# Forget sums copied into the key tile by two four-row transfers in place of eight one-row transfers

**Profiler page.** How to read it: one execution, slowest core, us unless ns; L and a number is a source line. 1 busy time by engine, 2 the same in 40 slices (tenths; PEclk the granted TensorE clock), 3 DMA queues, 4 the chain that set the end, 5 groups by cost and what they waited for, 6 DMA issues and landing times.

```text
span 1436.5 us, 27569 instructions
## 1 busy us (share of the span) xinstructions
PE 1339.4 (93%) x11264; PEld 1275.4 (89%) x11264; DVE 909.4 (63%) x1469; ACT 791.4 (55%) x1458; POOL 503.0 (35%) x517
## 2 busy tenths in 40 slices
PE   0689999999999899999789999999998999999997
PEld 0589888888999799999778999999997899999997
DVE  1898476485447578676585448767678435876754
ACT  1255535455564476555567567646467646754643
POOL 0199999687023014022015021404042402140403
PEclk9999989999999999999899999999999999999999
DMA  9356644332355436554323324655553343555551
GB/s 386 116 197 235 220 158 138 133 126 97 98 179 193 132 125 188 187 189 160 121 76 102 132 90 156 203 170 174 161 174 104 106 125 115 168 181 176 176 155 52
DMA packets 63981, 221.91 MB, mean 154 GB/s; under 512 B 8400, under 2 KB 10480, under 8 KB 62832
## 3 DMA queue, kind: packets, MB, share of 16 engines
q1 hardware_dynamic: 63856, 220.15, 47.0%
HBM read 219.06 MB, written 1.05 MB: 153 GB/s over the span
## 4 chain that ended last, share of the span: by engine, by line
PE 78%; POOL 7%; DVE 7%; ACT 3%; DMA 2%; SPq 1%; issue 1%; DVEq 0%; ACTq 0%; POOLq 0%
PE bank L1354 76%; POOL w_ada_late L2577 4%; DVE arena L2128 3%; POOL arena L2579 2%; DVE weights_lo L2120 2%; PE bank L1357 2%; DMA raw_weights<-in_weights 1%; ACT arena L1708 1%; ACT weights_hi L1714 1%; SPq L1306 1%; SPq L1337 1%; ACT residual L1708 0%; POOL arena L2620 0%; POOL arena L2575 0%; DMA w_ada_late<-in_w_late 0%
## 5 line engine op out<-in xcount | busy, mean ns | idle before, releaser
L2120 DVE TENSOR_TENSOR weights_lo<-raw_weights,weights_hi 128x1024 fp32r<-128x1024 f32 (+1 forms) x367 | 457.3, 1249 | 301.1 <-ACT weights_hi L1714 300.5
L1714 ACT CAST weights_hi<-raw_weights 128x1024 fp32r<-128x1024 f32 (+1 forms) x367 | 379.9, 1037 | 434.8 <-PE bank L1354 411.0
L1354 PE MATMUL bank<-hin_hi,weights_hi 128*128 128x256 f32 (+1 forms) x1832 | 542.7, 296 | 16.7 <-POOL hin_lo L2553 11.0
L1354 PE MATMUL bank<-hin_lo,weights_hi 128*128 128x256 f32 (+1 forms) x1832 | 528.6, 289 | 0.0
L1354 PE MATMUL bank<-hin_hi,weights_lo 128*128 128x256 f32 (+1 forms) x1832 | 528.1, 288 | 0.0
L1354 PEld LDWEIGHTS bank<-hin_hi,weights_hi 128*128 128x128 f32 x1832 | 353.6, 193 | 27.3 <-issue 17.0
L1354 PEld LDWEIGHTS bank<-hin_lo,weights_hi 128*128 128x128 f32 x1832 | 352.5, 192 | 2.2 <-issue 1.5
L1354 PEld LDWEIGHTS bank<-hin_hi,weights_lo 128*128 128x128 f32 x1832 | 353.1, 193 | 0.0
L1354 PE MATMUL bank<-u_hi,weights_hi 128*128 128x272 f32 (+1 forms) x1056 | 312.6, 296 | 0.2
L1354 PE MATMUL bank<-u_hi,weights_lo 128*128 128x272 f32 (+1 forms) x1056 | 302.9, 287 | 0.0
L1354 PE MATMUL bank<-u_lo,weights_hi 128*128 128x272 f32 (+1 forms) x1056 | 302.7, 287 | 0.0
(11 more groups left out here) (125 smaller groups left out, 1110.2 us busy)
## 6 DMA issues: line engine op xcount, KB each, us to landing
raw_weights<-in_weights SPq DMA_DIRECT2D x343, 512.0 KB, 3.6
w_ada_late<-in_w_late SPq DMA_DIRECT2D x32, 512.0 KB, 4.0
raw_weights<-in_weights SPq DMA_DIRECT2D x24, 384.0 KB, 3.0
arena<-in_w_early SPq DMA_DIRECT2D x8, 1024.0 KB, 11.9
arena<-in_bias SPq DMA_DIRECT2D x8, 256.0 KB, 2.6
residual<-in_x SPq DMA_DIRECT2D x1, 1024.0 KB, 13.7
out_x<-residual SPq DMA_DIRECT2D x8, 128.0 KB, 2.0
constants<-in_consts SPq DMA_DIRECT2D x1, 952.0 KB, 5.6
```

The costliest lines, as they stand in the source:

```text
L1354: return e.matmul(dst, left, right, start=start, stop=stop)
L1714: e.copy(unit_hi(i), unit_raw(i)).then_inc(S["split_hi"], 1)
L2120: return e.tensor_tensor(dst, a, b, op)
```

**Starting point.**

| what | value |
|---|---|
| time, median of 3 (lowest to highest) | 1435.37 us (1433.24 to 1435.65) |
| the profiled execution: time, span | 1438.32 us, 1436.5 us |
| TensorE busy (matmuls) | 1339.4 us, 93% of the span |
| VectorE, ScalarE, GpSimd busy | 909.4, 791.4, 503.0 us |
| chain that ended last: PE, POOL, DVE, ACT, DMA, SPq | 78, 7, 7, 3, 2, 1% |
| mean granted TensorE clock | 0.977 of full speed |

**Task.**

```python
def forgetting_attention(q, k, v, log_f):
    c = jnp.cumsum(log_f.astype(jnp.float32), axis=1)          # (B, L, H)
    c_k = jnp.transpose(c, (0, 2, 1))
    ...
    def block(inp):
        q_b, c_b, start = inp
        logits = (jnp.einsum('bqhd,bkhd->bhqk', q_b, kf)
                  + c_b[..., None] - c_k[:, :, None, :])
        ...
        return jnp.einsum('bhqk,bkhd->bqhd', jax.nn.softmax(logits, axis=-1), vf)

def second_block(x, meta_tokens, ...):
    ...
    for i in range(DEPTH_2):                                    # two layers
        xn = rms_norm(h, attn_norm[i])
        gq, gk, gv, gr, glr, fq, fk, fv, ff = jnp.split(xn @ w_in[i], cuts, axis=-1)
        ...                                                     # gated linear attention from gq, gk, gv, gr, glr
        log_f = jax.nn.log_sigmoid((ff + b_forget[i]).astype(jnp.float32))
        o_fox = forgetting_attention(fq..., fk..., fv..., log_f)
        ...
        h = h + jnp.concatenate([o_gla, o_fox], axis=-1) @ w_out[i]
        h = h + conv_ffn(rms_norm(h, ffn_norm[i]), w_up[i], conv_w[i], conv_b[i], w_down[i])
```

**Patch.** The order of the heads among the 8 forget rows becomes 0, 2, 4, 6, 1, 3, 5, 7. It is made on the host, in the columns of the thin weight unit and in the forget biases. So rows 0 to 3 of `thin` are the even heads and rows 4 to 7 the odd ones, and one transfer of four rows of 272 numbers writes the extra row of four heads: the destination is one partition with four pieces of 1,088 bytes, the source four partitions. The wait of the scores counts two transfers a layer, and `fox_max` reads the query's sum of head h from the column of its new row.

```diff
+FORGET_ORDER = [0, 2, 4, 6, 1, 3, 5, 7]
+FORGET_ROW = [FORGET_ORDER.index(h) for h in range(8)]
...
-                for h in range(FOX_HEADS):
-                    row = EXTRA[h % 2]
-                    e.dma_start(fkx[row:row + 1, h, :], thin[h:h + 1, 4, :]).then_inc(S["fox_c"], 16)
+                for r, row in enumerate(EXTRA):
+                    e.dma_start(by_parity(fkx)[row:row + 1, r, :, :], thin[4 * r:4 * r + 4, 4, :]).then_inc(S["fox_c"], 16)
...
-                pe.wait_ge("fox_c", 16 * FOX_HEADS * (l + 1))
+                pe.wait_ge("fox_c", 16 * 2 * (l + 1))
...
-                    cq = small[0:w, 104 + 8 * tile + h:105 + 8 * tile + h]
+                    cq = small[0:w, 104 + 8 * tile + FORGET_ROW[h]:105 + 8 * tile + FORGET_ROW[h]]
...
-        thin[:, (1 + l) * P + 32:(1 + l) * P + 40] = w2[:, 3088:3096]
+        thin[:, (1 + l) * P + 32:(1 + l) * P + 40] = w2[:, [3088 + h for h in FORGET_ORDER]]
...
-        "params8": np.ascontiguousarray(np.stack([v["a_log"][0], v["dt_bias"][0], v["b_forget_2"][0], v["b_forget_2"][1]], axis=1)),
+        "params8": np.ascontiguousarray(np.stack([v["a_log"][0], v["dt_bias"][0], *(v["b_forget_2"][l][FORGET_ORDER] for l in range(LAYERS))], axis=1)),
```

**Predicted.** TensorE, busy 93% of the span, was taken as the path, standing still for the last copy. 6.8 us from issues plus 2.6 from its pace made 9.4, cut to 6 for VectorE's maxima: 1429.5 us, range 1425.0 to 1433.5.

**After the run.** Run time went down by 0.61%.

| | before | after |
|---|---|---|
| time, median of 8 (lowest to highest) | 1433.15 us (1431.89 to 1436.06) | 1425.25 us (1422.64 to 1432.03) |
| ratio to before | 1 | 0.9939 (95% interval 0.9923 to 0.9954) |
| span of the profiled execution | 1436.5 us | 1420.8 us |
| TensorE busy (matmuls) | 1339.4 us | 1327.3 us |

The ratio makes a gain of 0.0061 x 1433.15 = 8.7 us (6.6 to 11.0); the quotient of the two medians alone, 0.9945 or 7.9 us, lies inside that interval. TensorE's instructions are the same in both kernels and in the same order.

The account below looks back on a forecast made before the run.

Parts of the forecast that it names:

- Six issues fewer: SyncE's queue: with two copies the last lands six issues of 0.634 us earlier, 3.8 us; with the second layer's 3.0, 6.8 us.
- A four-row copy could have landed late: Copies before the scores: rows one after another at 1.73 us each, landing 1.4 us later per layer, 1438.2 us; slower, chance 0.04.
- The clock: TensorE's 12 score matmuls behind the standstill: about 0.9 + 1.7 = 2.6 us more back if TensorE no longer slows after it.
- the discount for VectorE: VectorE's maxima of the scores, idle only 0.92 and 1.71 us before: if they set the pace, 2.6 us; 6 taken of 9.4.

**Why the time fell by more than was forecast.**

**The main cause.** The eight copies were issued one after another in SyncE's queue, 0.63 us apiece, at the end of a chain that held TensorE for 4.16 us in the first layer and 3.02 us in the second. The second of two four-row copies lands about as soon after its issue as the eighth one-row copy did, so the scores start 3.7 and 3.2 us earlier by the trace. With eight copies put back and the new order of the heads kept, the kernel took 1436.13 us against 1435.24 us before (ratio 1.0005), against a ratio of 0.9939 for the change: the copies are the whole gain. By the traces it is 8.1 us around the copies, some 5.3 us of it from the earlier landing and 2.8 us from TensorE's clock, which no longer falls behind the pause.

**Six issues fewer: right.** The forecast was 3.8 us in the first layer, which leaves 0.36 us of the wait, and all 3.0 us in the second, 6.8 in all. The trace has 0.49 us of wait left in the first layer and none in the second; counted from the first issue, the scores start 3.67 + 3.17 = 6.8 us earlier (first layer: 741.64 - 735.33 = 6.31 us before, 730.26 - 727.62 = 2.64 us after).

**A four-row copy could have landed late: it did not.** The scores start 1.90 us after the second four-row issue, and started 1.87 us after the eighth one-row issue. The Trainium skill says in "DMA: Bandwidth & Descriptors", in the anatomy of one DMA (written for GpSimd's path, while these copies go out on SyncE's), that the fixed part of a transfer is mostly the wait for the receipt of its last byte, whatever its size. The two numbers agree with a fixed part that does not grow with the size; what it is made of, no run here shows.

**The clock: right in kind, a little too small.** Behind the pause the 12 score matmuls took 2.95 and 3.68 us where they take 2.1, and 2.6 us were put down for that. The granted clock was at its lower level, 1.2 GHz of 2.4, for about 3.4 us in each layer (0.94 on average over the 28.82 us from the first issue to the transposes of the first layer, 0.93 over the 25.94 us of the second). In the first layer it took in the weight products behind the scores as well, another 0.7 us, which the forecast left out. With the pause of the old kernel filled by unread matmuls and the copies left as they were, the clock stayed up and 2.8 us came back over the two layers by the trace (timed: 1432.47 us against 1435.24 us, ratio 0.9984, 0.9966 to 1.0002; that time by itself does not exclude that nothing came back). With eight copies in the new order the lower level lasted about 6.8 us in each layer, and the same two stretches were another 1.02 + 1.05 = 2.1 us longer; so this part is 2.8 us in one execution and 2.8 + 2.1 = 4.9 us in another. The Trainium skill's page "TensorE: Matmul & The Clock Gate" (Part 1, the HAM clock gate) says that the clock follows how busy the engine was of late, with these two levels, and that the cost varies from run to run of one kernel; the runs agree: pauses of 4.16, 4.18, 3.02 and 3.02 us were followed by the lower level, those of 0.49, 1.18 and 1.42 us were not.

**The step that failed: the discount for VectorE.** The forecast's sum was 6.8 + 2.6 = 9.4 us. It was cut down because VectorE, which takes the maxima of the scores, had been idle for only 0.92 and 1.71 us when they came: "If the maxima set the pace, only 2.6 us reaches the end; with everything it is 9.4 us. I take 6 us." This discount of 3.4 us was too large; about 1.8 us was lost. By the two traces TensorE's lead grows to 6.8 + 3.1 = 9.9 us (3.1 us is what it gains while the old kernel runs at the lower clock), and 8.1 us of it stay: 28.82 to 24.43 us from the first issue to the transposes in the first layer, 25.94 to 22.24 us in the second. Some 0.7 us is lost again in the first layer and 1.1 us in the second. The timed gain is 8.7 us (6.6 to 11.0), and 1433.15 x 0.9939 = 1424.4 us lies just under the range of 1425.0 to 1433.5; the changed kernel's own median, 1425.25 us, stands at its edge. Part of the miss is the base: the forecast stood on 1435.37 us for the kernel before, and from there the ratio gives 1426.6 us, inside the range.

The two idle times were read rightly, and the first maxima did move by only 1.0 and 1.8 us. What was wrong was to take them for all the slack that VectorE had. Over the whole stretches it was busy for 21.16 of 28.82 us and 18.66 of 25.94 us, so it had been idle for 7.7 and 7.3 us, room enough for the 4.4 and 3.7 us by which they became shorter. These were its waits in the first layer's stretch (who waited, for whom: us in total, times, longest), first of the kernel before, then of the changed one:

```profile
DVE weights_lo L2120 <- ACT weights_hi L1714: 2.7, 3, 1.3
DVE arena L2128 <- PE bank L1354: 1.8, 2, 0.9
DVE arena L2128 <- ACT arena L1708: 1.6, 1, 1.6
DVE small L2503 <- ACT arena L1708: 1.0, 2, 0.8
```

```profile
DVE arena L2131 <- ACT arena L1711: 1.6, 1, 1.6
DVE weights_lo L2123 <- ACT weights_hi L1717: 1.2, 1, 1.2
```

The waits for the scores (1.8 us) and for ScalarE's exponentials (1.0 us) are gone, and the one for the high parts of the weights is down from 2.7 to 1.2 us: VectorE was waiting for work that comes earlier when TensorE does. And TensorE doesn't wait for the first maxima: it has weight products between, and in the first layer of the changed kernel it needs the first finished head only 18.9 us after the scores start (730.26 to 749.16), with a wait of 0.3 us. This account of VectorE is read from the traces; no run tested it by itself.

**Where the rest was lost.** In the second layer TensorE now waits 1.05 us for low parts of the layer's input, which VectorE makes behind the gated sums (running sums for the other attention). With these sums moved behind the two subtractions that TensorE waited for, that wait went and one for ScalarE grew from 0.58 to 1.65 us: the stretch took 22.19 us for 22.24. So in either order it is the gated sums, and the work of ScalarE behind them, that hold TensorE there. In the first layer it is only read from the trace: a new wait of 0.5 us for a low part of the weights from VectorE, and 0.3 us for GpSimd.

**What to carry to other kernels.**

A row of small copies on one queue costs its issues, one after another (0.63 us each here), and where the last of them releases TensorE that sum is a pause; where the data can be laid out so that one transfer carries several rows, it is worth arranging that on the host. A pause in TensorE can cost more than its length: here those of 3.0 to 4.2 us brought a slower stretch behind them, and shortened to 1.2 and 1.4 us they did not. An engine that had only just become free need not bound the lead: before discounting for it, count its waits over the whole stretch and look how far ahead its result is used.

**What the runs showed that was not expected.**

- The span of two executions can differ by 7.7 us in a stretch where two kernels do the same work, at a granted clock of 0.97 against 0.98. Profiles of two kernels have to be compared between the same instructions.
- The clock also fell without a pause of TensorE, behind 20 small matmuls (64 x 16) of the gated attention, in some executions and not in others. In the profiled execution of the kernel before, it fell in the first layer, in that of the changed kernel in the second. These two stretches ran at half (the kernel before, then the changed one; columns as in the view by stretches, the granted clock is the third number from the end):

```profile
838.10:841.50 3.40, 3.40 (x14) 2.94 (x13) 0.50 (x1) 1.32 (x3) 0.22 (x1) 0.51 0.36 139
```

```profile
1177.40:1180.80 3.40, 3.40 (x13) 2.96 (x13) 0.50 (x1) 1.49 (x4) 0.76 (x1) 0.50 0.30 110
```

It costs about 1.6 us in either place, and these are the -1.6 and +1.7 us between the two kernels outside the stretches of the change.
